# Next queries projected between attention's products, two gate groups between its last products, and weights laid out chunk by chunk in device memory

**Profile.** The page is one execution under the profiler, slowest core; times in us unless marked ns, Lnnn a source line. Parts: engine busy times, 40 slices in busy tenths (PEclk is TensorE's granted clock), DMA queues, the critical chain, the costliest instruction groups (busy, mean ns, idle before and its releaser), DMA issues.

```text
span 3442.7 us, 75607 instructions; the slowest of 8 cores (3431.4 to 3442.7 us)
## 1 busy us (share of the span) xinstructions
PE 3332.4 (97%) x28704; PEld 1927.7 (56%) x28704; DVE 1767.9 (51%) x2809; ACT 1644.2 (48%) x2541; POOL 182.1 (5%) x212
## 2 busy tenths in 40 slices
PE   6999999999999999999999999999999999999998
PEld 5566547444756644744476664474447666456443
DVE  3567523653567731464357772257354766225635
ACT  3578615322268841632228883263133887335313
POOL 0000000001000000000100000000010000000000
PEclk9999999999999999999999999999999999999999
DMA  7634322324554332222454432332255352322225
GB/s 181 122 75 91 69 31 38 44 31 57 109 102 92 88 56 37 38 38 37 56 124 98 91 78 45 45 41 37 33 71 132 79 99 68 48 38 38 38 37 135
DMA packets 444124, 238.05 MB, mean 69 GB/s; under 512 B 204416, under 2 KB 433920, under 8 KB 443776
## 3 DMA queue, kind: packets, MB, share of 16 engines
q0 software_dynamic: 216320, 109.07, 25.0%
q1 hardware_dynamic: 227456, 124.16, 13.2%
HBM read 308.70 MB, written 33.55 MB: 99 GB/s over the span
## 4 chain that ended last, share of the span: by engine, by line
PE 90%; DMA 3%; DVE 3%; issue 2%; ACT 1%; SPq 1%; DVEq 0%; ACTq 0%; POOL 0%; POOLq 0%
PE ps L192 90%; DMA arena<-vd 2%; ACT arena L590 1%; DVE arena L901 1%; DVE arena L852 1%; SPq L1170 1%; DMA arena<-w_in 0%; DVE arena L826 0%; DMA arena<-x 0%; DMA vd<-arena 0%; DVE arena L948 0%; DVEq L830 0%; SPq L1158 0%; POOL arena L1126 0%; ACTq L594 0%
## 5 line engine op out<-in xcount | busy, mean ns | idle before, releaser
L192 PE MATMUL ps<-arena 128*128 128x512 bf16 (+5 forms) x28704 | 3332.4, 280 | 98.1 <-ACT arena L590 44.0
L192 PEld LDWEIGHTS ps<-arena 128*128 128x128 bf16 (+1 forms) x28704 | 1927.7, 103 | 1502.5 <-issue 271.9
L590 ACT ACTIVATE arena<-ps 128x512 bf16<-128x512 f32 (+3 forms) x1700 | 1254.3, 756 | 1512.4 <-PE ps L192 1457.7
L826 DVE TENSOR_TENSOR arena<-ps,arena 128x512 bf16<-128x512 f32 (+2 forms) x768 | 518.7, 688 | 740.1 <-PE ps L192 712.1
L826 DVE TENSOR_TENSOR arena<-arena 128x1024 bf16<-128x1024 bf16 (+2 forms) x1032 | 631.9, 624 | 336.1 <-ACT arena L590 314.9
L590 ACT ACTIVATE arena<-arena 128x512 bf16<-128x512 f32 (+3 forms) x556 | 277.1, 533 | 170.6 <-DVE arena L826 127.2
L1126 POOL DMA_DIRECT2D arena<-w_in x144 | 126.1, 878 | 2151.2 <-PE ps L192 2150.3
L901 DVE CAST arena<-ps 128x512 bf16<-128x512 f32 x128 | 88.5, 692 | 224.0 <-PE ps L192 224.0
L826 DVE TENSOR_TENSOR ps<-ps,arena 128x512 f32<-128x512 f32 x128 | 79.8, 692 | 130.3 <-PE ps L192 130.3
L852 DVE SCALAR_TENSOR_TENSOR arena<-arena 128x512 bf16<-128x512 f32 (+1 forms) x160 | 108.0, 745 | 5.3 <-ACT arena L590 5.3
L870 DVE CAST arena<-ps 128x512 bf16<-128x512 f32 x64 | 43.9, 687 | 113.8 <-PE ps L192 113.8
(11 more groups left out here) (9 smaller groups left out, 32.8 us busy)
## 6 DMA issues: line engine op xcount, KB each, us to landing
arena<-w_in POOLq DMA_DIRECT2D x144, 512.0 KB, 7.2
arena<-vd SPq DMA_DIRECT2D x96, 768.0 KB, 8.3
vd<-arena SPq DMA_DIRECT2D x128, 192.0 KB, 2.0
arena<-w_o POOLq DMA_DIRECT2D x32, 512.0 KB, 6.8
arena<-x SPq DMA_DIRECT2D x8, 1024.0 KB, 11.7
arena<-w_pb POOLq DMA_DIRECT2D x16, 512.0 KB, 6.5
arena<-w_pa POOLq DMA_DIRECT2D x16, 512.0 KB, 5.8
out<-arena SPq DMA_DIRECT2D x16, 512.0 KB, 3.4
```

What stands on the lines that cost most here:

```text
L192: return eng.matmul(out, lhsT=lhsT, rhs=rhs, start=start, stop=stop, skip_group_check=True)
L590: return eng.activation(out=out, in_=in_, func=func, scale=scale)
L826: return eng.tensor_tensor(out=out, in0=a, in1=b, op=op)
```

**Starting point.**

- time, median of 3 runs: 3466.8 us (3445.69 to 3738.69)
- time of the profiled execution: 3444.28 us
- its span, slowest core: 3442.7 us (cores 3431.4 to 3442.7)
- TensorE busy: 3332.4 us, 97%
- VectorE busy: 1767.9 us, 51%
- ScalarE busy: 1644.2 us, 48%
- DMA queue of the weights (q0): 216320 packets, 109.07 MB, 25.0% of 16 engines
- other DMA queue (q1): 227456 packets, 124.16 MB, 13.2%
- weight chunk from `w_in`, issue to landing: 7.2 us median
- chain of waits, TensorE's part: 90%

**Computes.**

```python
# D_MODEL 1024, BATCH 8, SEQ 2048, DEPTH 4, 16 heads of 64, patterns (128,1),(512,4),(2048,16)
for layer in range(DEPTH):
    h = rmsnorm(x, g_norm[layer])
    proj = h @ w_in[layer]                       # 1024 x 9216
    a_u, a_v, a_gate, q, k, v, b_gate, gate_logits = jnp.split(proj, splits, axis=-1)
    y_a = chunked_spatial_gating(gelu(a_u), gelu(a_v), w_s, b_s, g_v) * silu(a_gate)
    y_b = dilated_attention(q, k, v) * silu(b_gate)
    g_a, g_b = jnp.split(sigmoid(gate_logits), 2, axis=-1)
    merged = g_a * (y_a @ w_proj_a[layer]) + g_b * (y_b @ w_proj_b[layer])
    x = x + merged @ w_out[layer]
return rmsnorm(x, g_final)
```

**Patch.** Three things. (1) In each turn of attention's loop, the projection of the next queries stands behind `values(n - 1, 1)` and ahead of `values(n - 1, 2)` and `values(n - 1, 3)`; before, it stood behind all three. The orders of ScalarE and VectorE are as they were. (2) In the last turn (n = 32), where there is nothing to project, gate groups (1, 3) and (2, 0) are put ahead of `values(31, 2)` and `values(31, 3)`, into banks 4 and 0; the loop behind attention leaves them out. (3) The host stores each weight chunk as 128 rows of 2048 consecutive fp32 numbers, so that a load reads 8 KB per partition in one piece; before, it read eight pieces of 1 KB per partition.

```diff
 def weight_chunks(d):
-        w_in = lambda base, j: d["w_in"][l, :, base + j * WCOLS: base + (j + 1) * WCOLS]
-        sq = lambda name, j: d[name][l, :, j * WCOLS:(j + 1) * WCOLS]
+        w_in = lambda base, j: d["w_in"][l, base // WCOLS + j]
+        sq = lambda name, j: d[name][l, j]
...
+        def late_gate(n, f2, s, bank):
+            if n == 32:
+                if f2 == 2:
+                    gate_w.append(acquire())
+                project(("bg", l, f2, s), bank, gate_w[f2 // 2], f2 % 2 * 128, s)
...
             scores(n, 0)
             scores(n, 1)
             values(n - 1, 1)
-            values(n - 1, 2)
-            values(n - 1, 3)
             qk_half(n, 0, 0)
             qk_half(n, 0, 1)
+            late_gate(n, 1, 3, 4)
+            values(n - 1, 2)
+            late_gate(n, 2, 0, 0)
+            values(n - 1, 3)
             scores3(n, 0)
             scores3(n, 1)
             qk_half(n, 1, 0)
...
-        for j in range(4):
-            w = acquire() if j else gate_w[0]
+        release()
+        for j in range(1, 4):
+            w = acquire() if j > 1 else gate_w[1]
             for f2 in range(2):
-                if 8 * j + 4 * f2 + 3 < EARLY:
-                    continue
                 bs = next_banks()
                 for s in range(4):
-                    if 8 * j + 4 * f2 + s < EARLY:
-                        continue
-                    project(("bg", l, 2 * j + f2, s), bs + s, w, f2 * 128, s)
+                    if 2 * j + f2 > 2 or s:
+                        project(("bg", l, 2 * j + f2, s), bs + s, w, f2 * 128, s)
             release()
...
 def gpsimd_program(eng, m, sem, v, d, chunks):
-        eng.dma_start(out=m.W[i % NSLOT], in_=w.rearrange("(kt p) f -> p kt f", p=128)).then_inc(sem["w"][i % NSLOT], 16)
+        eng.dma_start(out=m.W[i % NSLOT], in_=w.rearrange("p (kt f) -> p kt f", kt=8)).then_inc(sem["w"][i % NSLOT], 16)
...
+    in_chunks = lambda w: np.ascontiguousarray(
+        f32(w).reshape(NL, 8, 128, -1, WCOLS).transpose(0, 3, 2, 1, 4)).reshape(NL, -1, 128, 8 * WCOLS)
```

More of the change, by code:

```diff
@@ L1219, in build @@
     dram("out", [D, S], F32, "ExternalOutput")
-    dram("w_in", [NL, D, 9216], F32, "ExternalInput")
+    dram("w_in", [NL, 36, 128, 8 * WCOLS], F32, "ExternalInput")
     for name in ("w_pa", "w_pb", "w_o"):
-        dram(name, [NL, D, D], F32, "ExternalInput")
+        dram(name, [NL, 4, 128, 8 * WCOLS], F32, "ExternalInput")
     dram("w_s", [NL, 128, 1024], F32, "ExternalInput")
@@ L1267 @@
     by_residue = lambda a, n: a.reshape(128, 128 // n, n).transpose(0, 2, 1).reshape(128, 128)
+    in_chunks = lambda w: np.ascontiguousarray(
+        f32(w).reshape(NL, 8, 128, -1, WCOLS).transpose(0, 3, 2, 1, 4)).reshape(NL, -1, 128, 8 * WCOLS)
     shared = {
-        "w_in": f32(w_in), "w_pa": f32(w_proj_a), "w_pb": f32(w_proj_b), "w_o": f32(w_out),
+        "w_in": in_chunks(w_in), "w_pa": in_chunks(w_proj_a), "w_pb": in_chunks(w_proj_b), "w_o": in_chunks(w_out),
         "w_s": f32(f32(w_s).transpose(0, 3, 1, 2)).reshape(NL, 128, 1024), "bs": np.ascontiguousarray(np.broadcast_to(f32(b_s).reshape(NL, 1, 1024), (NL, 128, 1024))),
```

**Outcome.** Change in run time: +1.8%.

| | before | after |
|---|---|---|
| ratio of times, after to before | | 1.0184 (95% interval 1.0158 to 1.0211) |
| median of 6 runs each | 3526.23 us | 3553.78 us |
| lowest of them | 3445.69 us | 3509.96 us |
| span of core 3 in the profiled execution | 3435.6 us | 3503.4 us |
| TensorE waits for ScalarE, core 3 | 43.6 us, 38 times | 111.8 us, 98 times |

The change makes the kernel 1.8% slower, about 63 us on 3446.

What follows compares the result with a forecast made beforehand. In attention TensorE has hardly a gap and ScalarE, in fixed order, runs right behind it without slack. 3446 + 78 (late logarithms) + 2 (gate groups) - 8 (weights) = about 3518 us, range 3475 to 3542.

Steps and rivals of the forecast that it cites:

- the path from the logarithm over the exp to the scores: First half of attention's turns: no slack, logarithms 1.4 us later, TensorE idle some 1.3 us, 60 turns, about +78 us.
- The copy of the queries: TensorE's wait for this copy, 23.9 us over 60 times, belongs to the turn's other half, whose order is unchanged.
- Attention's end: Two gate groups delay the last products; the first group behind needs a bank freed later: 0 to +1 us per layer, about +2.
- The weights: Longer pieces act at the start alone, where 17.13 us of weights and 14.14 of x stand in chain: 8 us less.
- the base of the sum: Whole kernel: the starting time of 3446 us, to which the predicted terms were added.

**Why the prediction was right in its main mechanism and wrong in its range.**

**The main cause.** Nearly all of the loss comes through ScalarE, not through TensorE's work. ScalarE takes its instructions in a fixed order: first the logarithms of the previous task's outputs, which need all products, then the exp that frees the PSUM banks for TensorE's next scores. With 8 matmuls of a projection put ahead of the last two products, the outputs were complete 1.5 us later, ScalarE idled until then, the exp came late, and TensorE stood still for 1.08 us before the scores, in 15 turns of each of 4 layers. Making only the logarithm wait until the projection was done, with TensorE's order untouched, cost a ratio of 1.0187 (1.0164 to 1.0211); the full change cost 1.0184 (1.0158 to 1.0211). With the projection put back and the rest of the change kept, the ratio was 1.0004 (0.9986 to 1.0023), so the order of the projection carries about 62 us (0.0180 of 3446 us). The two gate groups cost about 8 us more, and the layout of the weights gives 7 back.

**Where TensorE waits for ScalarE.** The prediction said that the path from the logarithm over the exp to the scores had no slack, that the logarithm would move by 1.4 us and leave a gap of 1.3 us, and that nothing would give it back: 60 times 1.3, 78 us. The logarithm moved by 1.5 us and the gap is 1.08 us; by the turns of the second layer, 1.08 us a turn (1.16 between turns that nothing else disturbs), that makes 65 to 70 us, and by the runs it is 62. The step that was mis-sized is the slack. Take the turn's first exp as the start. It stands at 1161.73 us in the trace of before (core 4) and at 1165.51 in that of after (core 3), in rows that merge it with what follows at once:

```profile
1161.73 3.16 ACT L590 ACTIVATE arena<-ps 128x1024 bf16<-128x1024 f32 x4 [0.60 <-PE ps L192]
```

```profile
1165.51 1.94 ACT L598 ACTIVATE arena<-ps 128x1024 bf16<-128x1024 f32 x2 [0.66 <-PE ps L193]
```

Counted from there, the logarithms moved from 1.96 to 3.45 us, by 1.49, but the exp of the third pattern only from 4.02 to 5.27, by 1.25: before, it started 2.06 us after the logarithms (1165.75 less 1163.69), and now 1.82 (1170.78 less 1168.96). That 0.24 us was idle time in which ScalarE had waited for the scores of the third pattern, which are long complete now, and it could be read before the change from the 2.06 us, of which the logarithms and their Exp fill 1.83. Another 0.17 us lies between the exp's shift and TensorE's gap; I haven't broken it down.

The Trainium skill, Perfetto Trace Analysis, "Optimization Strategy", says that a gap that repeats on the engine that should be saturated can mean that there isn't enough SBUF or PSUM for the next tile. By that page, the trace agrees in part: the 60 new gaps are waits for a pair of PSUM banks, but the number of banks didn't change, only when ScalarE came to empty them.

**The copy of the queries.** The prediction said that the wait for this copy, 24 us in all, belongs to the other half of the turn and would stay. It stayed: 24.2 us in 60 waits before, 24.1 us in 61 after.

**Attention's end.** The prediction said that the two gate groups put between the last products make the next group wait for a bank that is freed one step later, 0 to 1 us a layer, about 2 us in all. This term was too small: the groups cost about 8 us, by two kernels that differ in nothing else (ratio 1.0004 with them, 0.998 without; the runs behind the first lie between 3441.77 and 3452.68 us, those behind the second between 3433.47 and 3439.09). In the second, third and fourth layer it is as the prediction said: TensorE's last wait, for an output bank to be normalised, grew from 3.12 to 3.85 us. Its row in the second layer after the change, on core 3:

```profile
1261.73 3.57 PE L193 MATMUL ps<-arena 128*128 128x512 bf16 x8 [3.85 <-DVE arena L834]
```

In the first layer it is not. There TensorE's wait was 0.40 us before, and after the change it is 4.27 us, for ScalarE; the same place on core 3, before and then after:

```profile
389.55 5.77 PE L192 MATMUL ps<-arena 128*128 128x512 bf16 x26 [0.40 <-DVE arena L826]
```

```profile
406.23 19.11 PE L193 MATMUL ps<-arena 128*128 128x512 bf16 x80 [4.27 <-ACT arena L598]
```

The groups behind attention take the banks 0 to 3 and 4 to 7 by turns, and in this layer they come from bank 3 to bank 4. Bank 4 holds one of the two moved gate groups, and ScalarE takes that one only behind the normalisation of the last outputs and seven Silus of earlier groups. In the kernel that has the gate groups and not the new order, all eight cores show the same wait of 4.27 us there, against 0.37 to 0.40 without the gate groups. The longer waits of the four layers make 6.1 us on core 3; the rest isn't broken down. Nothing was gained for it: TensorE had no gap between the last products that two groups could fill, and they put off the last product by what they take.

**The weights.** The prediction took 8 us off the start; the layout alone took 7 us (ratio 0.998). The size was right by luck, as the reason was not. It named the 17.13 us of weights and the 14.14 us of x on the chain ahead of the first sums, but TensorE's long run began at 35.44 us instead of 34.80. x landed later, its slowest load 22.5 us instead of 17.1. What was gained on this core, core 3, came at 85 to 101 us, where a chunk of weights for the first projections had taken 15.21 us and TensorE had waited 2.8 us for it. Over the eight cores attention's first logarithm starts 3.3 us sooner by the medians (124.8 and 121.5 us), so about half of the 7 us lies ahead of it; the rest isn't broken down. On core 3, in the 20 us from 100 us, which begin right behind this wait, the mean granted clock was 0.91 of 2.4 GHz before; in the changed kernel, without the wait, it was 1.00.

The Trainium skill, DMA: Bandwidth & Descriptors, "Queues, rings and completion order", says that each DMA engine goes round the queues that have work and changes only after a whole packet, typically some 9 to 17 descriptors. No run here shows these turns. What the runs show is that the packets which the profile counts for the weights' queue grew from about 0.5 KB (109.07 MB in 216320) to 3.6 KB (in 29952), and that the loads of x, which run beside them, got longer; that the one brings the other by way of these turns is not shown.

**The sum and the range.** 78 + 2 - 8 was 72 us; measured were about 63 (0.0184 of 3446 us), made up of 62 for the order, 8 for the gate groups and -7 for the weights. So the way and the size of the change held, in part by luck: the first term was some 15 us too high, and the second 6 too low. The range, 3475 to 3542 us, didn't hold the median of 3553.78. The step that failed is the base of the sum, 3446 us: it is the lowest time of before and not a median, while the median of before, measured along with the change, was 3526.23, 80 us more than the base and more than the whole change. On the base that the prediction used, the ratio makes 3509 us, which the range holds.

**What to carry to other kernels.**

Before moving work ahead of something, ask which other engine waits for what is pushed back, and what stands behind that wait in its fixed order. Here 1.7 us of useful work, moved and not added, cost 1.08 us a turn, because ScalarE's exp stood behind a logarithm that waited for the products. Whether such a move costs anything is read from the idle time of the other engine between the two: with 4 of the 8 matmuls put ahead of the last product alone, the loss was 22 us, about a third of the whole and not half. A result that is put early into a bank holds that bank until its reader comes, and the reader's order is fixed too: one such group made TensorE wait 4.27 us where it had waited 0.40. A cheap test is to leave the order alone and add only the wait.

**What was not expected of the hardware.**

Longer pieces in one queue went with slower loads in another that runs beside it, with nothing else changed: with the weights read in 8 KB pieces instead of 1 KB, their queue took 18.7% of the 16 engines' span instead of 25.0%, but the slowest load of x at the start went from 15.4 to 17.1 us over the eight cores to 22.3 to 23.6. GpSimd also needed less time to issue a load, 528 ns instead of 873 (medians of the loads from `w_in`, core 3).
